# Four weight sums moved from VectorE to GpSimd, and the sums of the activations started earlier, in a float32 decoder layer

**Profile.** The page is one execution under the profiler, slowest core; times in us unless marked ns, Lnnn a source line. Parts: engine busy times, 40 slices in busy tenths (PEclk is TensorE's granted clock), DMA queues, the critical chain, the costliest instruction groups (busy, mean ns, idle before and its releaser), DMA issues.

```text
span 792.6 us, 11949 instructions
## 1 busy us (share of the span) xinstructions
PE 784.3 (99%) x4670; PEld 667.5 (84%) x4670; DVE 474.7 (60%) x927; ACT 310.2 (39%) x552; POOL 46.1 (6%) x43
## 2 busy tenths in 40 slices
PE   9999999999999999999999999999999999999997
PEld 7878899889878788788888888999999998888885
DVE  4935432645766776647526688777777754422347
ACT  5212056253546666652315352333233323222235
POOL 1300100000000000002200540000000000000000
PEclk9999999999999999999999999999999999999999
DMA  6941335250311111136341533333333354222202
GB/s 213 337 151 54 107 74 145 62 155 4 108 54 54 54 54 41 41 137 135 130 127 60 156 106 107 107 106 95 89 90 97 106 164 155 106 107 106 106 1 106
DMA packets 101273, 83.31 MB, mean 105 GB/s; under 512 B 16960, under 2 KB 94832, under 8 KB 101232
## 3 DMA queue, kind: packets, MB, share of 16 engines
q1 hardware_dynamic: 100992, 82.46, 34.8%
q10 hardware_dynamic: 240, 0.29, 0.1%
HBM read 77.44 MB, written 5.29 MB: 104 GB/s over the span
## 4 chain that ended last, share of the span: by engine, by line
PE 99%; DMA 0%; ACT 0%; issue 0%; DVE 0%; ACTq 0%; DVEq 0%
PE bank L1696 28%; PE bank L1697 28%; PE bank L1698 28%; PE bank L1929 2%; PE bank L1948 2%; PE bank L1916 2%; PE bank L1830 1%; PE bank L1871 1%; PE bank L1852 1%; PE bank L1793 1%; PE bank L1720 1%; PE bank L1737 1%; PE bank L1743 1%; PE bank L1746 1%; PE bank L1943 1%; PE bank L1883 0%
## 5 line engine op out<-in xcount | busy, mean ns | idle before, releaser
L1006 DVE TENSOR_TENSOR w_lo<-w_raw,w_hi 128x2048 fp32r<-128x2048 f32 (+2 forms) x29 | 64.5, 2224 | 79.5 <-ACT w_hi L643 79.4
L1696 PE MATMUL bank<-n_hi,w_hi 128*128 128x512 f32 x272 | 108.8, 400 | 0.0
L1698 PE MATMUL bank<-n_hi,w_lo 128*128 128x512 f32 x272 | 106.1, 390 | 0.0
L1697 PE MATMUL bank<-n_lo,w_hi 128*128 128x512 f32 x272 | 106.0, 390 | 0.0
L1696 PE MATMUL bank<-h_hi,w_hi 128*128 128x512 f32 (+1 forms) x272 | 99.5, 366 | 0.8 <-issue 0.8
L1697 PE MATMUL bank<-h_lo,w_hi 128*128 128x512 f32 (+1 forms) x272 | 99.1, 364 | 0.0
L1698 PE MATMUL bank<-h_hi,w_lo 128*128 128x512 f32 (+1 forms) x272 | 99.0, 364 | 0.0
L643 ACT CAST w_hi<-w_raw 128x2048 fp32r<-128x2048 f32 (+2 forms) x29 | 53.6, 1849 | 61.8 <-PE bank L1698 59.6
L1696 PE MATMUL bank<-w_hi,a_hi 128*128 128x512 f32 (+1 forms) x180 | 69.2, 385 | 0.0
L1697 PE MATMUL bank<-w_lo,a_hi 128*128 128x512 f32 (+1 forms) x180 | 69.2, 384 | 0.0
L1698 PE MATMUL bank<-w_hi,a_lo 128*128 128x512 f32 (+1 forms) x180 | 69.2, 384 | 0.0
(11 more groups left out here) (287 smaller groups left out, 1536.2 us busy)
## 6 DMA issues: line engine op xcount, KB each, us to landing
w_raw<-in_w_ffn_in_dram SPq DMA_DIRECT2D x44, 512.0 KB, 5.0
w_raw<-in_w_in_dram SPq DMA_DIRECT2D x37, 512.0 KB, 4.8
w_raw<-in_w_ffn_out_dram SPq DMA_DIRECT2D x22, 512.0 KB, 3.6
w_raw<-in_w_out_dram SPq DMA_DIRECT2D x8, 512.0 KB, 3.7
w_raw<-in_w_in_dram SPq DMA_DIRECT2D x12, 256.0 KB, 4.6
xs<-in_x_dram SPq DMA_DIRECT2D x4, 512.0 KB, 4.7
wck_k<-in_w_ck_dram SPq DMA_DIRECT2D x1, 2048.0 KB, 11.5
wck_v<-in_w_cv_dram SPq DMA_DIRECT2D x1, 2048.0 KB, 14.5
```

The source lines that it names most:

```text
L1006: dve.tensor_tensor(wlo[u % 2][:, 0:n], raw[u % 2][:, 0:n], whi[u % 2][:, 0:n].bitcast(F32), ALU.subtract).then_inc(lo_done, 1)
L1696: pe.matmul(dst, w[0], x_[0], start=start, stop=False)
L1697: pe.matmul(dst, w[0], x_[1], start=False, stop=False)
L1698: return pe.matmul(dst, w[1], x_[0], start=False, stop=stop)
```

**Timings so far.**

| what | us |
|---|---|
| median of three runs (792.44 to 794.71) | 792.73 |
| the profiled execution, its own time | 794.71 |
| span of its trace, first to last instruction | 792.6 |
| PE busy in the span | 784.3 (99%) |
| DVE busy | 474.7 (60%) |
| ACT busy | 310.2 (39%) |
| POOL busy | 46.1 (6%) |

**Reference program.**

```python
h = rmsnorm(x, norm_ffn[l])
gt, up = jnp.split(h @ w_ffn_in[l], 2, axis=-1)
x = x + ((jax.nn.silu(gt) * up) @ w_ffn_out[l]).astype(x.dtype)
return rmsnorm(x, norm_final)
```

**Patch.** Five edits:

1. POOL no longer waits for `r_ready` ahead of its `t_sums`, only for `h_lo`.
2. `weight_sums` moves from DVE to POOL. POOL's first waits for the raw weights; the seven in its loop wait for the raw weights and for `lo_done` of the sums before, which they overwrite.
3. DVE's three t1 operations move from behind the split of unit 3 to right behind the chain of `rsqrt`, ahead of the copy of `rrow`.
4. DVE's `parts_of_t` is cut in two (block 0, then 2, 1, 3) and moves ahead of the gate product of unit 2.
5. ACT rounds block 0 first, not last.

```diff
@@ gpsimd
             pool.wait_ge(h_lo, 2 * TT)
-            pool.wait_ge(r_ready, 2)
...
+            def weight_sums(i, begins=False):
+
+                pool.wait_ge(raw_full[1], i * 32 + raw_count(U_IN + SEVEN_FROM))
+                if not begins:
+                    pool.wait_ge(lo_done, i * 2 + (U_IN + SEVEN_FROM - 1))
+                w = slot_view(raw, 1, KC, 256)
+                pool.tensor_tensor(s7[:, 2], w[:, 0:4, 0:P], w[:, 0:4, P:256], ALU.subtract).then_inc(s_sums, 1)
+                pool.tensor_tensor(s7[:, 0], w[:, 0:4, P:256], w[:, 4:8, P:256], ALU.add).then_inc(s_sums, 1)
+                pool.wait_ge(s_sums, i * 4 + 2)
+                pool.tensor_tensor(s7[:, 1], s7[:, 0], w[:, 0:4, 0:P], ALU.subtract).then_inc(s_sums, 1)
+                pool.wait_ge(s_sums, i * 4 + 3)
+                pool.tensor_tensor(s7[:, 3], w[:, 4:8, 0:P], s7[:, 1], ALU.subtract).then_inc(s_sums, 1)
+
+            weight_sums(0, True)
+            with pool.Fori(1, SEVEN_N) as i:
+                weight_sums(i)
@@ scalar, parts_of_t
                 act.wait_ge(x2_out, 16)
+                act.wait_ge(t1_made, 3)
+                act.copy(thi[:, 0], t7[:, 0]).then_inc(t_hi, 1)
                 for n, b in enumerate((2, 1, 3)):
...
-                act.wait_ge(t1_made, 3)
-                act.copy(thi[:, 0], t7[:, 0]).then_inc(t_hi, 1)
@@ vector, parts_of_t and weight_sums
-            def parts_of_t():
-
-                dve.wait_ge(t_made, 3)
-                for n, b in enumerate((2, 1, 3, 0)):
-                    dve.wait_ge(t_hi, n + 1)
...
-            def weight_sums(i):
...
+            def parts_of_t(n):
+
+                for b in ((0,), (2, 1, 3))[n]:
+                    dve.wait_ge(t_hi, (1, 3, 2, 4)[b])
+                    dve.wait_ge(t_made, 3)
...
@@ vector, the order
             link(dve.tensor_scalar(rhalf[:, 1, :], st[:, 3, 0:4], 0.5, None, ALU.mult))
-            spread_r(1, 4)
-            ffn_in_act(0, 0)
-            ffn_in_lo(0, 1)
-            ffn_in_act(0, 1)
-            ffn_in_lo(1, 0)
             t1 = t7[:, 0]
...
             dve.tensor_tensor(t1, t1, hlo[:, 0:4, 0:256].bitcast(F32), ALU.subtract).then_inc(t1_made, 1)
+            spread_r(1, 4)
+            ffn_in_act(0, 0)
+            ffn_in_lo(0, 1)
+            ffn_in_act(0, 1)
+            ffn_in_lo(1, 0)
+            parts_of_t(0)
+            parts_of_t(1)
             ffn_in_act(1, 0)
             ffn_in_lo(1, 1)
-            parts_of_t()
-            weight_sums(0)
             plain_lo(0)
...
             plain_lo(1)
-            weight_sums(1)
             seven_act(0)
```

More of the change, by code:

```diff
@@ L1460, in ffn_in_act @@
                                   ALU.mult).then_inc(gu_free, 1)
-            def parts_of_t():
-                dve.wait_ge(t_made, 3)
-                for n, b in enumerate((2, 1, 3, 0)):
-                    dve.wait_ge(t_hi, n + 1)
-                    dve.tensor_tensor(tlo[:, b], t7[:, b], thi[:, b].bitcast(F32), ALU.subtract).then_inc(t_lo, 1)
-            def weight_sums(i):
[L1471 to L1478, removed]
+            def parts_of_t(n):
+                for b in ((0,), (2, 1, 3))[n]:
+                    dve.wait_ge(t_hi, (1, 3, 2, 4)[b])
+                    dve.wait_ge(t_made, 3)
+                    dve.tensor_tensor(tlo[:, b], t7[:, b], thi[:, b].bitcast(F32),
+                                      ALU.subtract).then_inc(t_lo, 1)
             def plain_lo(i):
@@ L1584, in _ @@
                 plain_lo(i + 1)
-                weight_sums(i + 1)
                 seven_act(i)
```

**Predicted.** PE's row of matmuls was taken to bound the kernel. The late start of unit 2 costs 12.5 or 11.5 us, other terms 0; the middle, 12.0, on 792.7 gives 804.7 us, range 799.0 to 809.0.

**Effect.** Slower: a run takes 1.5% more time than it did.

| kernel | median us (runs) | lowest to highest |
|---|---|---|
| before | 793.41 (4) | 792.44 to 794.71 |
| after | 805.76 (4) | 804.50 to 806.15 |

The ratio is 1.0152, with a 95% interval of 1.0132 to 1.0172: slower by 12.3 us. The forecast was 804.7. The profiled execution has a span of 804.1, 11.5 more than before.

What follows compares the result with a forecast made beforehand.

Steps and rivals of the forecast that it cites:

- What bounds, and who holds whom: Whole kernel: PE bounds; a DVE instruction reading two SBUF operands and a POOL tensor_tensor exclude one another whole.
- Rival A: Inverse root on DVE: small instructions too short to be held, r ready at 445.3, loss 6.9 us; chance 0.18.
- B: DVE beside POOL: DVE keeps the port, each stretch pays for one POOL operation, loss 1.5 us; chance 0.05.
- C: Unit 1 to 2: t1 fits DVE's 4.15 us gap, PE's stop at 455.2 goes, 791.8 us; chance 0.04.
- D: Main case plus cold unit 2 (2.6) and tight loop (2.8): loss 17.4, 810.1 us; chance 0.07.
- The tie: Inverse root: DVE's next and POOL's next issue together; one or two small instructions pass per POOL operation, r 458.4 or 454.8.
- the slower order: Inverse root: one small instruction per POOL operation, r at 458.4, w_lo of unit 2 at 468.5, loss 12.5 us.
- PE's stop: Unit 1, turn of r: PE stands from 447.25 until 454.9 or 458.5.
- t1 ahead of the copy: DVE before unit 2: three t1 operations, 3.7 us alone, stand behind the late root and delay w_lo of unit 2.
- the faster order: Inverse root: two small instructions per POOL operation, r at 454.8, w_lo of unit 2 at 467.5, loss 11.5 us.
- The clock: PE around its stop: clock falls to 1.2 GHz, slowing the rest of unit 1; cost taken as 0, range 0 to 3.
- The weight sums: Loop of seven products: POOL's sums delay even_lo by 0.5 us, slack 1.0, cost 0; at worst 0.4 in each of 7 rounds.

Runs made afterwards that it cites:

- e1: The kernel before with only POOL's wait for r_ready ahead of its t_sums taken away: 804.24 us, ratio 1.0142 to before.
- e2: The kernel before with only DVE's three t1 operations moved ahead of the copy of r: 800.13 us, ratio 1.0085 to before.
- e6: The changed kernel with POOL's seven t_sums operations replaced by seven memsets, which read nothing: 797.04 us, ratio 1.0051 to before.
- e4: The changed kernel with POOL's wait for r_ready put back: 802.60 us, ratio 1.0109 to before.
- e3: The kernel before with only the weight sums moved from DVE to POOL: 793.70 us, ratio 1.0013 to before.
- e5: The changed kernel with each of POOL's seven t_sums operations cut into two of 128x512: 802.98 us, ratio 1.0119 to before.
- e8: The kernel before with weight sums on POOL, waiting in the loop for even_lo of the round: 792.46 us, ratio 0.9993 to before.

**Why the prediction was right, point by point.**

- **What bounds, and who holds whom.** Right: the hold per instruction of the earlier trace rows was the mechanism, and it covers 128x4 as it covers 128x2048. Rival A, that small ones slip by, is refuted by L1032's 2.19. B is refuted by the six holds in one stretch of DVE work, C by the stop at L1961. D's tight loop shows in no round of this trace.
- **w_lo of unit 1.** Forecast 4.0 long, was 3.98; it cost nothing.
- **The tie.** I left it open between one and two per POOL instruction, r at 458.4 or 454.8. It is two here. But twelve are held, not nine, and six POOL instructions let them through: 457.42. The Trainium skill (SBUF — State Buffer, Who interferes with whom) counts tensor_scalar among those that can take the shared ports. The trace agrees: L1027 took 2.37 and L1029 2.24. With those three held and two per POOL instruction the root needs six POOL instructions, the last of which the forecast had ending at 457.7; the 13.1 in the forecast belonged to the slower order, which didn't happen.
- **PE's stop.** 10.2, inside the 7.7 to 11.3 of the forecast.
- **t1 ahead of the copy.** It ran free of POOL from 457.66 to 461.4, and w_lo of unit 2 ended at 467.51, where the faster order had 467.5. That this came out to the hundredth is partly luck. The forecast had r 2.6 too early in the faster order, and then had t1 wait for POOL's end at 457.7; in the trace r itself came just then, as the held tensor_scalars used up the rest of POOL's chain. And in the sum this step looked like a share of the loss: in e1, without it, unit 2 is only 0.35 earlier.
- **The clock.** Zero was the right term for the changed kernel. It fell and rose ahead of unit 2, as taken, and the slow part fell on unit 1. Of the 2.1 between the end of unit 1 at the usual pace (457.48 + 7.95) and w_lo at 467.51 it used up 1.6, so that the forecast second stop of 1 to 5 us was 0.4. Two sizes were off elsewhere. Where a stop comes just ahead of a unit (e2) it costs 3.1, the top of my 0 to 3. And I had reasoned from stops of 7 to 11 us, but after 1.9 us in e6 the granted clock was 0.52 from 448 to 450 too. That the start of the program runs at 1.2 GHz was read from the lengths of the earlier trace rows alone: the granted clock of those windows reads 1.00, and it is e2's 0.63 for one matmul at a granted 0.50 that bears it out.
- **The weight sums.** No cost in the profiled execution. "At the worst 0.4 in each of 7 rounds" was too small: 0.53 (e4). The slack behind u4 was misread. I took 1.0, up to 518.52, but in the trace of before the first matmul of the seventh product (L1696) starts at 518.23, so it is 0.75, against a hold of 1.14 in e4. And the traces have a tie where I had placed the sums with even_lo 0.5 late: DVE won it in e3's trace, POOL in five rounds of e4's and in two of e5's and e6's. That this is what spreads e3's times is an inference, which e8 bears out.
- **The sum.** 12.0 for 11.65 in the trace and 12.3 in the medians. It was the middle of two orders, 11.5 and 12.5, and the faster one is what came.

**What to carry to other kernels.**

Before work is given to GpSimd, list what VectorE does in that stretch, and look for chains of small dependent instructions: each pair of them can cost one whole GpSimd instruction. Here a chain of twelve, 2.4 us long, became 14.7. This goes for instructions with two operands in SBUF beside a GpSimd instruction that reads SBUF, and for tensor_scalar beside both kinds that were run, tensor_tensor and memset. A wait that seems idle may be what keeps the two apart; order the chain first. Cutting the GpSimd work into short pieces shortened the chain's delay (PE's wait from 10.2 to 2.6 in e5), but moved part of the hold to what came after, and 10.1 us of loss remained. And an edit's worth depends on its neighbour: the early t1 cost 7.3 us alone, and at most 0.35 beside the other one.

**What the runs showed that I had not expected.**

- A tensor_scalar of four elements per partition is held by a POOL memset (2.52 and 2.69 us), while tensor_tensor and scalar_tensor_tensor beside it are not (0.16).
- The alternation is regular: 0.16 and 2.19 through the nine instructions with two operands, 0.16 and 1.11 to 1.15 with halves. The gaps are 0.03 to 0.04 between DVE's instructions and 0.08 between POOL's. That their order decides who comes next is my reading. The one run with another gap, 0.06 between memsets (e6), let one instruction through per memset and not two, as it should by that reading; no run varied the gap alone.
- Hundredths of a microsecond in the issue of two instructions decide 0.53 us per round of a loop. With both at 533.40 DVE got through (e3), with POOL 0.02 ahead POOL did (e4).
